# Expert stage of a transformer layer: TensorE's program written out over 32 experts, and rings of four in place of pairs

**Profiler page.** The page is one execution under the profiler, slowest core; times in us unless marked ns, Lnnn a source line. Parts: engine busy times, 40 slices in busy tenths (PEclk is TensorE's granted clock), DMA queues, the critical chain, the costliest instruction groups (busy, mean ns, idle before and its releaser), DMA issues. The chain is left out here.

```text
span 1736.0 us, 32869 instructions
## 1 busy us (share of the span) xinstructions
PE 1458.3 (84%) x12424; PEld 940.3 (54%) x12425; DVE 635.8 (37%) x1342; ACT 484.8 (28%) x962; POOL 312.3 (18%) x541
## 2 busy tenths in 40 slices
PE   5999999899898989899879994576867777687777
PEld 3778696757555546655544553354534444454455
DVE  3556565510567622176752115121212121112122
ACT  3333433212445411354541110121212121121122
POOL 5000000000000000000000000343434443534345
PEclk8999999999799999799999996898889898988899
DMA  5100100230300000000019216697889596979891
GB/s 151 25 25 24 44 24 29 58 82 1 63 1 1 1 2 0 1 1 1 1 38 416 92 73 266 235 377 313 330 353 416 228 405 261 414 285 360 365 378 42
DMA packets 80251, 268.23 MB, mean 155 GB/s; under 512 B 32636, under 2 KB 55376, under 8 KB 67840
## 3 DMA queue, kind: packets, MB, share of 16 engines
q1 hardware_dynamic: 59440, 236.81, 35.1%
q0 software_dynamic: 11616, 25.21, 3.9%
q10 hardware_dynamic: 9072, 4.41, 1.0%
HBM read 254.05 MB, written 18.87 MB: 157 GB/s over the span
## 5 line engine op out<-in xcount | busy, mean ns | idle before, releaser
L1599 PE MATMUL ps<-wu,m_xT 128*32 128x256 f32 x5120 | 344.5, 421 | 166.6 <-DVE m_mid L1659 91.0
L1599 PEld LDWEIGHTS ps<-wu,m_xT 128*32 128x32 f32 x5120 | 205.3, 121 | 298.3 <-issue 132.3
L1653 DVE STREAM_TRANSPOSE m_xT<-m_xb 128x256 f32<-128x256 f32 x81 | 52.5, 648 | 471.7 <-DMA m_xb<-n_rows,m_get 243.3
L1366 POOL MEMSET m_xb<- 128x256 f32 x2 | 0.6, 312 | 1027.6 <-POOLq L1156 1027.6
L1647 ACT ACTIVATE m_sil<-ps 128x128 f32<-128x128 f32 x80 | 22.3, 279 | 509.2 <-PE ps L1599 509.2
L1608 PE MATMUL ps<-wd,m_mT 128*32 128x256 f32 x2560 | 159.2, 379 | 1.0 <-DVE m_yb L1670 1.0
L1608 PEld LDWEIGHTS ps<-wd,m_mT 128*32 128x32 f32 x2560 | 98.7, 110 | 42.9 <-DVE m_mT L1663 1.5
L401 PE MATMUL ps<-nT,h_wt 128*128 128x512 f32 x256 | 113.6, 605 | 4.0 <-DVEq L555 4.0
L411 PE MATMUL ps<-h_ww,nT 128*128 128x256 f32 x512 | 115.8, 379 | 0.0
L982 ACT ACTIVATE a_p<-ps,a_nmx 128x640 f32<-128x640 f32 (+5 forms) x192 | 107.3, 570 | 22.8 <-DVE a_nmx L1016 17.5
L1216 PE MATMUL ps<-o_wout,o_mT 128*128 128x512 f32 x256 | 113.2, 596 | 0.0
(11 more groups left out here) (265 smaller groups left out, 1927.8 us busy)
## 6 DMA issues: line engine op xcount, KB each, us to landing
wu<-in_moe_w_dram SPq DMA_DIRECT2D x64, 2048.0 KB, 14.2
wd<-in_moe_w_dram SPq DMA_DIRECT2D x32, 2048.0 KB, 13.8
xt<-in_x_dram SPq DMA_DIRECT2D x8, 512.0 KB, 5.2
h_wt<-in_w_in_dram SPq DMA_DIRECT2D x8, 512.0 KB, 5.0
h_ww<-in_w_in_dram SPq DMA_DIRECT2D x8, 512.0 KB, 5.0
o_wout<-in_w_out_dram SPq DMA_DIRECT2D x2, 2048.0 KB, 10.9
o_h<-in_x_dram SPq DMA_DIRECT2D x1, 4096.0 KB, 23.6
out<-o_h SPq DMA_DIRECT2D x8, 512.0 KB, 3.0
```

The costliest lines, as they stand in the source:

```text
L1599: last = nc.tensor.matmul(GU[s * BLK:(s + 1) * BLK], xT[:, kt], core.wu[q][:, :, kt, s * FW:(s + 1) * FW], start=kt == 0, stop=kt == KT - 1)
```

**Old kernel.**

| what | value |
| --- | --- |
| median of 3 runs | 1745.24 us (1744.16 to 1752.97) |
| the profiled execution | 1738.01 us, span 1736.0 us |
| mean granted clock of TensorE | 0.923 |
| TensorE matmul busy, whole span | 1458.3 us, 84% |
| TensorE busy in 1100 to 1700 us, by 100 us | 76, 73, 75, 75, 74, 74 us |
| DMA engines busy in the same stretches | 0.74, 0.87, 0.82, 0.86, 0.84, 0.85 |
| granted clock in the same stretches | 0.89, 0.86, 0.91, 0.87, 0.86, 0.91 |
| blocks run (activations at L1647) | 80 |

**Task.**

```python
def hier_moe(x, ...):
    ...
    padded = (counts + MOE_BLOCK - 1) // MOE_BLOCK * MOE_BLOCK
    pend = jnp.cumsum(padded)
    ...
    def expert_block(args):
        xb, e = args
        return (jax.nn.silu(xb @ w1[e]) * (xb @ w3[e])) @ w2[e]

    y_pad = lax.map(expert_block, (x_pad.reshape(nblk, MOE_BLOCK, D), blk_e)).reshape(P, D)
    y = jax.ops.segment_sum(y_pad[dest] * w_s[:, None].astype(x.dtype), tok_s, num_segments=N)
```

**Patch.** TensorE's loop over rounds becomes 32 copies, one for each expert, with one register load each (the end of its blocks; `nblk` goes). The rows, sums and results get four buffers instead of two, the indices of sums and of stores share one buffer (`row`), and the number of blocks is padded to a multiple of four instead of two, with the padding put ahead of position 8. Four gathers are issued before the first block; afterwards one step of GpSimd serves one block. Of the diff, TensorE's, GpSimd's and VectorE's parts:

```diff
+RING = 4
...
-    core.xb = [keep("m_xb0", [P, CW]), keep("m_xb1", [P, CW])]
-    core.hb = [keep("m_hb0", [P, CW]), keep("m_hb1", [P, CW])]
+    core.xb = [keep(f"m_xb{r}", [P, CW]) for r in range(RING)]
+    core.hb = [keep(f"m_hb{r}", [P, CW]) for r in range(RING)]
...
-            with g.Fori(1, pairs) as j:
-                for r in range(2):
-                    g.wait_ge(m["y_out"], j * 2 + r)
-                    g.sem_inc(m["go"], 1)
-                    choose(j * 2 + r - 2, r)
-                    choose_sum(j * 2 + r, r)
-                    g.wait_ge(x_in[r], j * 16 + 16)
-                    g.sem_inc(m["go"], 1)
-                    ahead(j * 2 + 2 + r, r)
-                    g.wait_ge(m["put_set"], j * 2 + r)
-                    g.sem_inc(m["go"], 1)
-                    store(r)
-                    g.wait_ge(m["sum_set"], j * 2 + r + 1)
-                    g.sem_inc(m["go"], 1)
-                    fetch_sum(r)
-                    g.wait_ge(m["get_set"], j * 2 + 3 + r)
-                    g.wait_ge(m["xt_out"], j * 2 + r + 1)
-                    g.sem_inc(m["go"], 1)
-                    fetch(r)
+            def step(j, r, early=False):
+                r2 = (r + 2) % RING
+                g.wait_ge(m["y_out"], j * RING + r + 2)
+                g.wait_ge(x_in[r], j * 16 + 16)
+                g.wait_ge(m["xt_out"], j * RING + r + 1)
+                if not early:
+                    g.wait_ge(put_done[r2], j * 16 + (16 if r >= 2 else 0))
+                g.sem_inc(m["go"], 1)
+                choose(j * RING + r + 2, r2)
+                ahead(j * RING + r + RING, r)
+                store(r)
+                g.wait_ge(m["row_set"], j * RING + r + 3)
+                g.sem_inc(m["go"], 1)
+                fetch_sum(r2)
+                g.wait_ge(m["get_set"], j * RING + r + RING + 1)
+                g.sem_inc(m["go"], 1)
+                fetch(r)
...
+            for r in range(RING):
+                step(0, r, r < 2)
+            with g.Fori(1, quads) as j:
+                for r in range(RING):
+                    step(j, r)
...
-            with pe.Fori(0, ROUNDS - 1) as i:
-                for q in range(NW):
-                    one(i, q)
-            for q in range(NW - 1):
-                one(ROUNDS - 1, q)
-            pe.wait_ge(core.wd_in[NW - 1], ROUNDS * 16)
-            nb = rest_of(NE - 1, NW - 1)
-            down(nb - 1, NW - 1)
+            at = 0
+            for p in range(NE):
+                i, q = p // NW, p % NW
+                end = pe.value_load(first[0:1, p + 1:p + 2], min_val=1, max_val=MAXBLK)
+                pe.wait_ge(core.wu_in[q], i * 32 + 32)
+                up(at, q)
+                if p:
+                    down(at - 1, (q - 1) % NW)
+                pe.wait_ge(core.wd_in[q], i * 16 + 16)
+                with pe.If(end > at + 1):
+                    with pe.Fori(at + 1, end) as b:
+                        up(b, q)
+                        down(b - 1, q)
+                at = end
+            down(at - 1, NW - 1)
...
+            def quad(j, early=False):
+                for r in range(RING):
+                    first_one = early and r == 0
+                    dve.wait_ge(m["u_done"], j * RING + r + 1)
+                    take_rows(j * 16 + (16 if r < RING - 1 else 32), (r + 1) % RING)
+                    hidden(j * RING + r, first_one)
+                    if not first_one:
+                        add_up(j * RING + r - 1, j * 16 + (16 if r else 0), (r - 1) % RING)
```

More of the change, by code:

```diff
@@ L1112 @@
 NW = 4
+RING = 4
+PADDED = 8
 ROUNDS = NE // NW
@@ L1316, in routing @@
     keep = Map(core, *R_PASSING)
-    rows = core.rows = keep("r_rows", [P, MAXBLK + 2], U32)
+    rows = core.rows = keep("r_rows", [P, MAXBLK + RING], U32)
     share = core.share = keep("r_share", [P, MAXBLK])
-    nblk = core.nblk = keep("r_nblk", [P, NE], I32)
-    first = core.first = keep("r_first", [P, NE + 3], I32)
-    core.xb = [keep("m_xb0", [P, CW]), keep("m_xb1", [P, CW])]
-    core.hb = [keep("m_hb0", [P, CW]), keep("m_hb1", [P, CW])]
+    first = core.first = keep("r_first", [P, NE + 2], I32)
+    core.xb = [keep(f"m_xb{r}", [P, CW]) for r in range(RING)]
+    core.hb = [keep(f"m_hb{r}", [P, CW]) for r in range(RING)]
     core.kept_end = keep.at
@@ L1341, in routing @@
     ci = w("r_ci", [P, NE], I32)
+    pad = w("r_pad", [P, 1])
     lane = w("r_lane", [P, 2, NT, 2, BLK])
@@ L1366, in _ @@
                 g.memset(t[:], 0.0).then_inc(m["cleared"], 1)
-            g.wait_ge(m["cleared"], 4)
+            g.wait_ge(m["cleared"], 2 * RING)
         @block.scalar
@@ L1432, in _ @@
             c.link(v.tensor_tensor(wt[:, 1], wt[:, 1], wt[:, 0], ALU.mult))
-            c(v.memset(rows[:, MAXBLK:MAXBLK + 2], VOID))
+            c(v.memset(rows[:, MAXBLK:MAXBLK + RING], VOID))
             dve.wait_ge(m["ranked"], 1)
@@ L1445, in _ @@
             c.link(v.tensor_tensor_scan(cnt[:, 1], cnt[:, 3], cnt[:, 0], 0.0, ALU.mult, ALU.add))
-            c(v.tensor_copy(nblk[:], cnt[:, 0]))
+            c.link(v.tensor_scalar(first[:, NE + 1:NE + 2], cnt[:, 1, NE - 1:NE], float(RING - 1), None, ALU.add))
+            c.link(v.tensor_scalar(first[:, NE + 1:NE + 2], first[:, NE + 1:NE + 2], RING.bit_length() - 1, None,
+                                   ALU.arith_shift_right))
+            c.link(v.tensor_scalar(first[:, NE:NE + 1], first[:, NE + 1:NE + 2], float(RING), None, ALU.mult))
+            c.link(v.tensor_tensor(pad[:], first[:, NE:NE + 1], cnt[:, 1, NE - 1:NE], ALU.subtract))
+            at = PADDED
+            c.link(v.tensor_scalar(cnt[:, 1, at:NE], cnt[:, 1, at:NE], pad[:], None, ALU.add))
             c.link(v.tensor_tensor(cnt[:, 2], cnt[:, 1], cnt[:, 0], ALU.subtract))
+            c.link(v.tensor_tensor(cnt[:, 2, at:at + 1], cnt[:, 2, at:at + 1], pad[:], ALU.subtract))
             c(v.tensor_copy(first[:, 0:NE], cnt[:, 2]))
[L1449 to L1453, removed]
             c.link(v.tensor_scalar(cnt[:, 2], cnt[:, 2], float(BLK), None, ALU.mult))
@@ L1483, in experts @@
 def experts(nc, core, a):
-    ps, first, nblk = core.ps, core.first, core.nblk
-    w = Map(core, core.kept_end, R_PASSING[1])
+    ps, first = core.ps, core.first
+    w = Map(core, core.kept_end, R_CONST[1])
     xb, hb = core.xb, core.hb
[L1489 to L1493, removed]
+    yb = [w(f"m_yb{r}", [P, CW]) for r in range(RING)]
+    get = [w(f"m_get{r}", [P, 1], U32) for r in range(RING)]
+    row = [w(f"m_row{r}", [P, 1], U32) for r in range(RING)]
     sil = w("m_sil", [P, FW])
@@ L1496, in experts @@
     mT = w("m_mT", [P, FT, BLK])
+    xT = w("m_xT", [P, KT, BLK])
     GU = ps[:, 0:2 * FW]
     Y = ps[:, HALF:HALF + CW]
[L1499 to L1502, removed]
+    m = core.sems("m_", "get_set row_set go xt_out u_done silu mid_done mt_out y_done y_out".split())
+    x_in, h_in, put_done = ([core.sem(f"m_{n}{r}") for r in range(RING)] for n in ("x_in", "h_in", "put_done"))
+    quads_of = lambda eng: eng.value_load(first[0:1, NE + 1:NE + 2], min_val=NE // RING, max_val=MAXBLK // RING)
     last_row = S * SEG - 1
@@ L1524, in fetch_sum @@
                 g.indirect_dma_start(out=hb[r][:], out_offset=None, in_=core.out_rows,
-                                     in_offset=bass.IndirectOffsetOnAxis(ap=sum_[r][:], axis=0),
+                                     in_offset=bass.IndirectOffsetOnAxis(ap=row[r][:], axis=0),
                                      bounds_check=last_row, oob_is_err=False).then_inc(h_in[r], 16)
             def store(r):
-                g.indirect_dma_start(out=core.out_rows, out_offset=bass.IndirectOffsetOnAxis(ap=put[r][:], axis=0),
+                g.indirect_dma_start(out=core.out_rows, out_offset=bass.IndirectOffsetOnAxis(ap=row[r][:], axis=0),
                                      in_=yb[r][:], in_offset=None, bounds_check=last_row,
@@ L1533, in choose @@
             def choose(b, r):
-                g.tensor_copy(put[r][:], core.rows[:, bass.ds(b, 1)]).then_inc(m["put_set"], 1)
-            def choose_sum(b, r):
-                g.tensor_copy(sum_[r][:], core.rows[:, bass.ds(b, 1)]).then_inc(m["sum_set"], 1)
+                g.tensor_copy(row[r][:], core.rows[:, bass.ds(b, 1)]).then_inc(m["row_set"], 1)
             def ahead(b, r):
                 g.tensor_copy(get[r][:], core.rows[:, bass.ds(b, 1)]).then_inc(m["get_set"], 1)
-            pairs = pairs_of(g)
-            g.sem_inc(m["put_set"], 1)
+            def step(j, r, early=False):
[15 more added lines that the diff above has]
+                fetch(r)
+            quads = quads_of(g)
             g.wait_ge(core.n2_stored, 16 * NT)
-            for r in range(2):
+            for r in range(RING):
                 ahead(r, r)
-            for r in range(2):
+            for r in range(RING):
                 g.wait_ge(m["get_set"], r + 1)
@@ L1551, in _ @@
             for r in range(2):
-                choose_sum(r, r)
+                choose(r, r)
             for r in range(2):
```

(83 more changed lines are left out.)

**Effect.** Change in run time: -3.6%.

The changed kernel took 1684.91 us (median of 8 runs, 1681.4 to 1687.65) against 1745.91 us of the kernel before on the same chips: a ratio of 0.9644, 95% interval 0.9627 to 0.9662, 61 us less. The forecast was 1702 us, 1675 to 1728. The spans of the profiled executions (1736.0 and 1684.2 us) are 52 us apart, since the one profiled of before was a quick one, 8 us under its median, and the one of the changed kernel 2 us above its own.

What follows compares the result with a forecast made beforehand. TensorE was taken to set the expert stage's pace, idle about a quarter of the time. 61 us gone, 24 back, 8 saved and 4 lost made 41 us: 1745 - 41 = 1704; the forecast was 1,702 us, between 1,675 and 1,728.

Steps and rivals of the forecast that it cites:

- The jumps' gaps, 61 us, go: TensorE's loop over four experts: six backward jumps, 10.2 us of gaps each, vanish when written out, 61 of 63.2 us.
- The rings bring the gathers no earlier, so their 91 us stay: GpSimd's gathers still follow the addition four blocks back, so TensorE's 91.0 us of waits behind m_mid stay.
- Where a jump hid a late gather, the wait comes out, 24 us back: At TensorE's six jumps, late gathers hidden by the gaps come out as waits, about 4 us each, 24 us back.
- 8 us from shorter GpSimd steps and the first gathers: In the expert stage, shorter steps and four first gathers issued at once save some 8 us.
- 4 us lost to a fuller DMA: In the expert stage, a fuller DMA, already 0.82 to 0.87 busy, costs 4 us.
- Slower by 24 new gaps of code fetched late: At expert entries, TensorE's fourfold code arrives late: 24 gaps of 4 us, about 1,780 us; chance of slower 0.04.
- the sum: Expert stage total: 61 us gone, 24 back, some 8 saved, 4 lost, making 41 us less, 1704 us.

**Why the prediction was nearly right, and its gain 20 us short.**

The main cause, shown: TensorE's loop over four experts jumped back six times, and each jump cost about 10 us, all effects taken together. With TensorE's program alone written out, and all else as before, the kernel took 1690.2 us, 58 of the 61 us. With the loop put back and everything else of the change kept, it took 1747.0 us, ratio 1.0007 to before. With two jumps instead of six, and all register loads kept, it took 1704.6 us, 41 us less for four jumps. At a jump TensorE stood for about 7 us, ran four matmuls and stood for about 3 us more; ahead of one such jump the DMA engines were full (share 1.02, 422 GB/s). The counts say that it waits for instructions: the packets of the instruction queue fall from 98 with six jumps to 87 with two and 81 with none, and three of them fall in the 12 us around a jump, against one in the same 12 us of the program written out. How much of the gap is due to the full DMA engines no run shows. By the Trainium skill, "Runtime: NRT & Kernel Launch", section "Instruction fetch mechanics", a taken branch whose target is outside the two pages held forces a fetch of the target page, while straight code is prefetched. The trace agrees on both halves: three packets more for a jump, and no issue wait on a first product at any of the 32 written-out entries.

Point by point:

- *The jumps' gaps, 61 us, go.* They did: the twelve gaps add up to 60.3 us, and the issue waits of TensorE on the first product went from 63.2 us to none.
- *The rings bring the gathers no earlier, so their 91 us stay.* They stayed. The gather of block c is issued behind the addition of block c-4 in both kernels, 4.7 us behind it before and 4.5 us after. A buffer more does not help a transfer that waits for something else. When, in the changed kernel, the gather was issued ahead of that wait, the kernel took 1636.7 us.
- *Where a jump hid a late gather, the wait comes out, 24 us back.* The total came out, 23.6 us more behind the product m_mid, but not as forecast, as six waits of about 4 us that the gaps had covered: this step was right by luck. At the six jumps m_mid was ready 0.8, 1.5, 0.4, 0, 0.8 and 1.0 us into the gap, so the gaps themselves covered 4.5 us. The 23.6 us are 20 more waits, 52 instead of 32; those of more than 3 us fell from 17 to 14, and the shorter ones rose from 15 to 38. An explanation, not tested: during a jump's 10 us the gathers of the next blocks catch up, and without it they are late, each by a little.
- *8 us from shorter GpSimd steps and the first gathers.* Not seen. With the loop put back, the rest of the change gave nothing, ratio 0.9984 to 1.003, so at most 3 us. That kernel waited 5.6 us less behind m_mid than the kernel before (85.4 against 91.0), and it needed 12.1 us instead of 6.7 from the end of the last product to the end, as the changed kernel does (12.2): so what little it gained while products ran, it lost at the end.
- *4 us lost to a fuller DMA.* The share rose from 0.79 to 0.86 in the stage; its cost was not separated.
- *Slower by 24 new gaps of code fetched late.* None appeared.

The jump whose gap runs from 1264.35 to 1271.52 us shows how little a gap covered. The product that TensorE would have waited for was ready at 1265.83 us:

```profile
1265.59 0.24 DVE L1659 TENSOR_TENSOR m_mid<-m_sil,ps 128x128 f32<-128x128 f32 x1
```

The step that failed is the sum, "61 gone, 24 back, some 8 us from shorter steps ..., 4 lost ...: 41 us". It has a term missing: the clock. The sum counted none, though the rows that it rested on held it. (It gives 1,704 us; no step leads from there to the 1,702 us of the forecast.) A first product of 64 matmuls takes 3.66 us where the granted clock is 1.00, as from 1132.0 to 1135.6 us. Behind the six jumps it took, without the gaps, 1.07 + 6.13, 1.07 + 5.28, 1.07 + 4.76, 1.07 + 4.73, 1.06 + 6.18 and 1.07 + 5.46 us. That is 17.0 us over six times 3.66. Over the stage TensorE's busy time for the same products fell by 21 us, from 474.8 to 453.6 us, and the granted clock rose from 0.89 to 0.94. In one such stretch of the kernel before, the first row ends with a jump's gap and the second holds the product behind it:

```profile
1172.00:1181.50 9.50, 2.33 (x44) 1.38 (x36) 1.60 (x4) 1.56 (x2) 5.79 (x9) 0.78 1.02 422
1181.60:1191.50 9.90, 7.17 (x68) 3.11 (x72) 0.00 (x0) 0.00 (x0) 0.00 (x0) 0.53 0.64 260
```

A granted clock of 0.53 means that nearly all of the stretch ran at 1.2 GHz instead of 2.4.

The idle part of the sum was close: 41 us forecast, 34 us found. Of issue waits 63.2 us went and 23.6 us came back behind m_mid, 39.6 us against the 37 us of the sum's first two terms, and 5.5 us were lost behind the last product. With the 21 us of clock the stage is 55 us shorter. Of the 61 us between the medians the rest comes from the two profiled executions, the one of before 8 us under its median and the one of the changed kernel 2 us above, less 3 us by which the stage began later.

The cleaner pair is the changed kernel and the one with its loop put back, which differ in TensorE's program alone: 64.1 us of issue waits gone, 29.2 us back behind m_mid, 23.5 us less of busy time, together 58 us, and the spans are 57.9 us apart. The clock's part is there in every run: over the whole span the mean granted clock was 0.909 to 0.923 in all executions with six jumps, 0.923 to 0.931 with two, and 0.931 to 0.939 in those of the changed kernel and of the one with TensorE's program alone written out. Its size in us is less steady: the stage was busy for 475, 477 and 483 us in three kernels with six jumps, for 474 us in the longest execution of the one with two, and for 462 and 454 us in the two with none.

**What to carry to other kernels.**

Look for idle time put down to issue that comes at equal intervals, and lay it beside the loops: here one pair of gaps at each jump back, about 10 us a jump, all effects taken together. Add to a gap what the clock takes from the work behind it, and take off what comes back as waits elsewhere, here 24 to 29 us of 64.

Before adding buffers for a late transfer, look at what its issue waits for. Here four buffers gave nothing, and moving one wait behind the gather gave 48 us more, with the same four buffers.

**What the runs showed of the hardware.**

- A jump back over 1,536 matmul and weight-load instructions stopped TensorE for 7.0 to 8.0 us, then after three or four matmuls for 2.4 to 3.6 us more, with the DMA engines full (1.02 in the stretch before one). With a body of 3,072 it stopped for 6.9 and 7.1 us, then for 2.8 and 3.45 us. The inner loop's jump back, over 192 such instructions, shows no such gap: the other issue waits of the kernel before are 0.5 us or less.
- A gather took 8.3 us to land in the kernel before (median), 9.0 us with the loop put back into the changed one, and 8.8 us where the DMA engines were full throughout (share 1.01), so full engines made it little later.
- 416 to 418 GB/s, held over 300 us, is the rate at which weights and rows together filled the DMA engines.
